# The order of the attention units: head by head through five token tiles, in place of two passes over the heads

**Trace summary.** How to read it: one execution, slowest core, us unless ns; L and a number is a source line. 1 busy time by engine, 2 the same in 40 slices (tenths; PEclk the granted TensorE clock), 3 DMA queues, 4 the chain that set the end, 5 groups by cost and what they waited for, 6 DMA issues and landing times. The chain is left out here.

```text
span 2789.3 us, 37841 instructions
## 1 busy us (share of the span) xinstructions
PE 2468.2 (88%) x14129; PEld 1759.5 (63%) x14129; DVE 881.9 (32%) x2089; ACT 487.3 (17%) x1062; POOL 318.9 (11%) x374
## 2 busy tenths in 40 slices
PE   7979968985699999999975999797779999999985
PEld 3558535584566677766653776477556777667654
DVE  1145318835511111111136122443711111111118
ACT  0022114512211111111101222101311111111110
POOL 0000000000022222222200000000012222222210
PEclk8679988998899999999997999888889999999997
DMA  9932121012499999999954140021389999999956
GB/s 384 372 124 75 45 100 36 1 61 82 194 369 411 393 406 406 401 398 391 381 194 135 41 64 17 0 91 50 123 338 406 404 401 406 395 406 392 381 194 234
DMA packets 193289, 676.74 MB, mean 243 GB/s; under 512 B 50274, under 2 KB 60130, under 8 KB 155836
## 3 DMA queue, kind: packets, MB, share of 16 engines
q1 hardware_dynamic: 158556, 599.88, 55.8%
q0 software_dynamic: 33408, 73.61, 6.8%
q10 hardware_dynamic: 1248, 2.23, 0.2%
HBM read 649.18 MB, written 69.93 MB: 258 GB/s over the span
## 5 line engine op out<-in xcount | busy, mean ns | idle before, releaser
L1355 PE MATMUL ps<-hgTB,w 128*128 128x128 f32 x4608 | 536.0, 277 | 16.1 <-ACT hgTB L1425 7.3
L1355 PEld LDWEIGHTS ps<-hgTB,w 128*128 128x128 f32 x4608 | 522.6, 193 | 32.4 <-ACT hgTB L1425 31.0
L1377 PE MATMUL ps<-w,hgTS 128*64 128x256 f32 x2304 | 264.5, 382 | 0.0
L1367 PE MATMUL ps<-w,hidTB 128*128 128x512 f32 x576 | 259.3, 593 | 0.5 <-DVE hidTB L1495 0.5
L1377 PEld LDWEIGHTS ps<-w,hgTS 128*64 128x64 f32 x2304 | 159.1, 137 | 127.4 <-issue 54.6
L1495 DVE TENSOR_TENSOR hidTB<-ps,silB 128x256 f32<-128x256 f32 x72 | 30.6, 425 | 514.0 <-PE ps L1355 499.3
L1367 PEld LDWEIGHTS ps<-w,hidTB 128*128 128x128 f32 x576 | 103.8, 190 | 104.2 <-issue 104.2
L1303 POOL DMA_INDIRECT y_pairs<-yS,toS x72 | 72.8, 1011 | 604.1 <-DVE fromS L1478 591.9
L1393 PE MATMUL ps<-w,hidTS 128*64 128x512 f32 x576 | 139.5, 605 | 0.8 <-DVE hidTS L1515 0.8
L374 PE MATMUL ps<-hT,ring 128*128 128x272 f32 x512 | 121.7, 396 | 12.6 <-PEq L256 12.6
L1280 POOL DMA_INDIRECT hgB<-h_rows,fromB x74 | 75.7, 1023 | 421.9 <-DVE fromB L1473 251.1
(11 more groups left out here) (393 smaller groups left out, 2980.1 us busy)
## 6 DMA issues: line engine op xcount, KB each, us to landing
w<-in_exp_w_dram SPq DMA_DIRECT2D x432, 1024.0 KB, 15.6
slab<-in_w_mod_dram SPq DMA_DIRECT2D x12, 4096.0 KB, 22.8
yt<-y_pairs SPq DMA_DIRECT2D x8, 4096.0 KB, 15.0
ring<-in_ab_w_in_dram SPq DMA_DIRECT2D x6, 2048.0 KB, 8.7
ring<-in_c_w_in_dram SPq DMA_DIRECT2D x4, 2048.0 KB, 11.8
w<-in_ab_w_out_dram SPq DMA_DIRECT2D x1, 4096.0 KB, 13.2
h_rows<-htok SPq DMA_DIRECT2D x8, 512.0 KB, 2.6
w<-in_c_w_out_dram SPq DMA_DIRECT2D x1, 4096.0 KB, 13.7
```

The costliest lines, as they stand in the source:

```text
L1355: last = pe.matmul(flat(bank)[:, m * P:(m + 1) * P], w13[0][b][:, a, k, m * P:(m + 1) * P], hgTB[:, k, :], start=(k == 0), stop=(k == KT - 1))
L1367: last = pe.matmul(flat(Y[half]), hidTB[:, k, :], w2[0][b][:, k, half * 512:half * 512 + 512], start=(k == 0), stop=(k == 1))
L1377: last = pe.matmul(flat(UPS)[f * SMALL:(f + 1) * SMALL, 0:2 * P].rearrange("p (a n) -> p a n", a=2), hgTS[:, k % 4, k // 4, :], w13[1][b][ ...
```

**Starting point.**

| what | before |
|---|---|
| median of 3 runs | 2789.52 us |
| profiled execution | 2791.05 us |
| its span | 2789.3 us |
| PE (TensorE matmul) busy | 2468.2 us, 88% |
| PEld (TensorE weight load) busy | 1759.5 us, 63% |
| DVE (VectorE) busy | 881.9 us, 32% |
| ACT (ScalarE) busy | 487.3 us, 17% |
| mean granted TensorE clock | 0.924 |

**Task.**

```python
def diff_attn_core(q, k, v, qpos, kpos, lam, t5_bias):
    s = jnp.einsum('bqhcd,bkhcd->cbhqk', q, k, preferred_element_type=jnp.float32) * HEAD_DIM ** -0.5
    ...
    p = jax.nn.softmax(jnp.where(visible, s + bias, -jnp.inf), axis=-1)
    a = p[0] - lam * p[1]
    return jnp.einsum('bhqk,bkhe->bqhe', a, v.astype(jnp.float32))

def band_core(q, k, v, qpos, kpos, rel_bias, valid):
    s = jnp.einsum('bqhd,bkhd->bhqk', q, k, preferred_element_type=jnp.float32) * HEAD_DIM ** -0.5
    ...
    p = jax.nn.softmax(jnp.where(valid, s + bias, -jnp.inf), axis=-1)
    return jnp.einsum('bhqk,bkhd->bqhd', p, v.astype(jnp.float32))
```

**Change tried.** Only the order of the list of units changes. All five tiles of head 0 come first, then those of head 1, and so on; within a head the order is 0, 3, 1, 4 (sample), 2. The number and shape of the units stay.

```diff
-    UNITS = [(tt, h) for h in range(12) for tt in (0, 3)] + [(tt, h) for h in range(12) for tt in (1, 2, 4)]
+    UNITS = [(tt, h) for h in range(12) for tt in (0, 3, 1, 4, 2)]
```

**Effect.** Change in run time: +1.8%.

The kernel with the new order takes 2852.53 us (median of 10 runs, 2851.63 to 2855.57). The ratio to the kernel before is 1.0177, with a 95% interval of 1.0127 to 1.0228. The times of the kernel before lie in two clusters, 2787 to 2790 us and 2826 to 2831 us in its ten runs, and the ratio counts runs of both: against the lower cluster (median 2789.13 us) the new order is 63 us or 2.3% longer, against the upper one (median 2828.93 us) 24 us or 0.8%. The trace shown ahead of the prediction is of the lower one.

A forecast was written before the change was run, and what follows sets the result against it. VectorE was taken to set the pace in two-map heads and TensorE in one-map heads, both unchanged in length. Only seams moved the sum, 0 to 2 us lost plus a few tenths either way: 2790 us, range 2782 to 2800.

The forecast's parts named there:

- both kinds stay as long as they were: Attention: two-map heads (0 to 3) and one-map heads (4 to 11) keep their lengths; the sum moves only at the seams.
- The rival named in the prediction: Two-map heads: longer unbroken stretch keeps the clock low, TensorE becomes the limit, some 15% of 71 us, end near 2800 us.
- The chance of 0.98 for a change within 2%: Whole kernel: 0.98 within 2%, 0.01 each for faster or slower by more; attention is 5% of the span.
- The bias loads: Start of attention: far bias waited for as before, 6.28 us; the sample's, needed near 431 us, has landed by then.
- tile 2 is now the last unit: End of attention: the last unit becomes tile 2 instead of the sample, a few tenths either way.
- one switch between the two kinds of heads is gone: Seam from TensorE's pace back to VectorE's: its slight overlap goes, an estimated 0 to 2 us lost.

**Why the prediction was wrong.**

The prediction was 2790 us, in a range of 2782 to 2800, and no change; the kernel took 2852.53 us.

- **Main cause.** TensorE's granted clock is 0.50 (1.2 GHz) through all eight one-map heads (4 to 11) of the new order, where it was 1.00 (2.4 GHz) in the trace before. A one-map head takes 16.40 us in place of 9.04; times eight that is 58.9 us of the 64.3 us between the two profiled spans.
- **The step that failed** is "both kinds stay as long as they were", the kinds being the two-map heads (0 to 3) and the one-map heads. It holds for the two-map heads: 17.76 us each, the sum of 6.64 and 11.12 for the two parts of one in the old order, with VectorE at 9.5 of 10 us. It fails for the one-map heads, whose pace TensorE sets and whose length therefore goes with its clock. The prediction priced them at the clock of one trace.
- **How the order does it.** Two things come together. The first is the clock at the entry. In the trace after it fell at 489 us, at the end of the two-map heads, and in no trace did the one-map heads come back from 0.50 without added work. With the sample's units of the one-map heads moved last and nothing else changed, the clock fell at 494 us and stayed at 0.50, and the kernel took 2848.93 us. With the one-map heads back in the old two passes and only the two-map heads in the new order, four of five runs took 2849 to 2853 us; the fifth took 2814.44 us, and its trace enters the one-map heads at 1.00. The second is that the five-tile mix loses the full clock when it has it. A burst of 24 scratch matmuls of 128x256 at the start of the one-map heads (12 us of added work) restored 1.00, but the clock fell back 15 us behind it, without a gap in TensorE's work, and the kernel took 2850.18 us. The same burst with the sample's units last held 1.00 through tiles 0, 3, 1 and 2 and took 2812.63 us on the same chip.
- **Why the old order is better.** Its first pass of one-map heads (tiles 0 and 3) ran at 1.00 in both traces of it. Only its second pass (tiles 1, 2 and sample) ran at 0.50 in one of them: 10.30 in place of 5.72 us a head, 37 us in all, with a fall at 512 us in the two-map heads just ahead of that pass; in the other trace those heads ended at 1.00. That makes the two clusters of its times, near 2789 and near 2829 us. The new order draws the first pass in as well. Of its head's 16.40 us, 10.30 belong to tiles 1, 2 and sample at the low clock, which leaves 6.10 us for tiles 0 and 3 in place of 3.32: 8 x 2.8 = 22 us, close to the 24 us between 2829 and 2852.5 us.
- **The rival named in the prediction** was the low clock, but in the wrong stretch. It feared that TensorE becomes the limit in the two-map heads, for about 10 us. There the first head took 18.30 us and the next ones 17.77 and 17.76: half a microsecond lost. With scratch matmuls in TensorE's gaps there the clock stayed at 1.00 to the end of the two-map heads, but the one-map heads then lost it by themselves, and the kernel took 2845.28 us.
- **The chance of 0.98 for a change within 2%** rested on attention being 5% of the span and 2% being 56 us. That does not bound a slowdown: attention alone ended 62.5 us later than in the trace before. That the ratio of 1.0177 still lies within 2% is luck, since half of the ten runs of the kernel before, by their times, carried the low clock in the second pass already.
- **What was right.** The bias loads cost nothing new (6.25 us of waiting in place of 6.28, none for the sample's). That tile 2 is now the last unit, and that one switch between the two kinds of heads is gone, lies inside the 5 us that the one-map heads do not explain, and was not separated.
- **A sign not read.** The three times before were 2787, 2790 and 2829 us. The 40 us between them are for the most part this same clock, in the second pass (37 us). One trace showed one of two levels, and the prediction took it for a property of the units.

That TensorE can be without a gap and keep 1.2 GHz goes against a sentence of the Trainium skill. Its page "TensorE: Matmul & The Clock Gate", Part 1, says that "the default state is throttled, and activity releases the throttle". The trace after disagrees for these units, and the measurement decides here: 116.00 of 116 us busy from 504 to 620 us at a granted clock of 0.50. During the burst of scratch matmuls, in contrast, the clock did rise to 1.00 (at 506 us, in a burst begun at 503 us).

What stays open is why tiles 0, 3, 1, sample and 2 in turn lose the clock, while 0, 3 and sample (37 us), 0, 3, 1 and 2 (46 us) and 1 and 2 (27 us) kept it, and why the other mixes are not of one kind: tiles 1, 2 and sample, entered at 1.00, kept it to the end in the trace before and lost it after 22 us with the two-map heads in the new order, and sample units alone lost it in one trace and kept it in another. Why the two-map heads end now at one level and now at the other is open as well: their gaps may be part of it, but a stretch with gaps also held 1.00. No run here tells more.

**What to carry to other kernels.**

In a stage whose pace TensorE sets, a duration from a trace is a duration at the clock that was granted there. Before moving units around, read that clock stage by stage, ask what each stage hands on to the next and what happens if it hands on the low level: the one-map heads here kept it to their end, at 1.8 times the time. A time that falls into two clusters 40 us apart is a reason to trace both before pricing anything.

**What was not expected of the hardware.**

- The granted clock fell from 1.00 to 0.50 while TensorE had no gap: at 530 us behind the burst, at 507 us behind the filled stretch, at 542 us with the one-map heads back in two passes, at 570 us among sample units alone.
- It stayed at 0.50 for 116 us of the one-map heads' gapless matmuls, and rose to 1.00 at 506 us in a burst of 128x256 ones that had begun at 503 us.
- The same program gave 1.00 or 0.50 in one stage from run to run, as two traces of the kernel before show: of the 55 runs timed beside these kernels, 21 lie at 2784 to 2790 us, 34 at 2822 to 2833 us, and none between.
